# First weights split one stage earlier, S5 sample blocks as columns, MLP sums on GpSimd: one change to a decoder layer

## The chip, the cores and the metric

The kernel runs on one core of a Trainium2 chip. The metric is the device time of one execution in microseconds; the profile is of one profiled execution. TensorE (PE) multiplies, VectorE (DVE), ScalarE (ACT) and GpSimd (POOL) do the elementwise work, SyncE (SP) issues most of the transfers.

## What is computed

One layer of a hybrid decoder for 1024 prompt tokens and 8 x 8 sample tokens (1088 rows) of width 1024. All heads read one normalised input; the MLP is a squared ReLU of width 4096.

```python
D_MODEL, SEQ, DEC_BATCH, DEC_SEQ, D_FF = 1024, 1024, 8, 8, 4096
h = rmsnorm(x, ln1)
x = x + concat[NSA(h), GatedDeltaNet(h), S5(h)] @ w_out
x = x + square(relu(rmsnorm(x, ln2) @ mlp_up)) @ mlp_down
y = rmsnorm(x, ln_f)
```

S5 is a linear recurrence over complex states; the outputs also hold the caches and the new states, `s5re_sample` and `s5im_sample` among them.

## The kernel before

The programs (blocks of instructions with a barrier between them) stand in this order: `feature_and_s5`, `query_projection`, `token_projection`, the delta net, `prompt_attention`, `project_and_mlp`. Every large product is made of three: an operand is split into a rounded part (ScalarE copies it to the rounded type, "hi") and a rest (VectorE subtracts, "lo"), and `triple` (L394 to L396) multiplies hi by hi, lo by hi and hi by lo. So the first product of a projection waits for a load, a ScalarE rounding and a VectorE rest of its first weights; later weight chunks are split while the chunk before is multiplied. `project` does this for the first three programs: `round_weights` on ScalarE (L461), `rest_of_weights` on VectorE (L478), chunk by chunk. Its units are (chunk, column group); hooks `side[...]` run other work at a given unit `u`.

**S5** is such other work, inside the features' 24 units (8 chunks of 3 groups, 24 matmuls each, banks 5 to 7). Tokens are cut in blocks of 8: 128 blocks of the prompt (`NBLK`), 8 of the samples (`NB`), 136 in all (`COLS`). At u=10 `products` (L1133) multiplies 128 block columns of `uT` by `bat` into banks 0 to 3, in 128 calls over 32 rows each; at u=11 taps go to bank 4 (L1099); at u=12 the same 128 calls run again for the 8 sample blocks, into the same banks, after VectorE has read the prompt's sums out (`g_read`). VectorE's `states` (u=9) multiplies the sums by phases (L1020 to L1023), adds, scans (L1031), multiplies back (L1035 to L1041) and signals `h_ready`; `sample_states` (u=13) adds decayed initial states to the sample sums (L1053 to L1056). GpSimd spreads the taps over four quarters in one operation (L826). At u=16 TensorE makes the outputs (L1143, L1148) and waits for all of these.

**Token projection** (`kvp`): its first chunk lies in `uT` since the query projection (`token_raw`), and is split when the program begins.

**project_and_mlp**: output projection, 4 weight chunks of 256 columns by 9 row tiles; the first chunk is split at its beginning (L3132, L3266), then the tiles of the mixed heads (L3201, L3271). Then norm, and the MLP. Its second product works on 16 groups; in 15 of them the product of 2 x 2 blocks is made by seven products instead of eight (`ORDER`), so there are 105 steps (`FAST`), each with 4 units for the step and, in the first six of a group, one "up" unit of the next group. Seven products need sums of blocks: 75 of the hidden values (`sum_left`, L3329) and 75 of the weights (`sum_right`, L3340), all 128x512, made on VectorE at the start of step n for step n+2, then rounded by ScalarE and given a rest by VectorE (L3347, L3353). VectorE also adds every unit's PSUM bank to its target (L3387); a unit waits for the addition eight units before. Targets 1, 4 and 5 are collected in `extra` and folded into the result (`fold`, L3405). The last group is done plainly: 16 units, two sample units; VectorE adds them (L3397), ScalarE squares and roots (L3252, L3254), and VectorE normalises each of the 9 row tiles with one operation (`final_normalise`, L3418).

## Time and profile before

| | |
|---|---|
| median of 3 runs | 1758.08 us (1751.84 to 1761.68) |
| profiled execution | 1756.58 us, span 1754.8 us |
| mean granted clock of TensorE | 0.937 |
| TensorE busy | 1624.0 us, 93% |
| VectorE / ScalarE / GpSimd busy | 1143.7 / 629.3 / 253.7 us |
| MLP loop | 980 to 1705 us of the span |
| after the loop | last 50 us |

All times of rows count from the span's start. A row of the timeline names start, duration, engine, line and operation, then what was written and read; in brackets stands the idle time before it and what ended that. A clock of 1.00 is TensorE's full clock, 0.50 the lower of its two.

### The profile page before, as it was taken

Reading aid. Unit: us, or ns where it says so; the run is one execution under the profiler, and the core shown is the slowest. Engines: PE = TensorE matmul, PEld = TensorE weight load, DVE = VectorE, ACT = ScalarE, POOL = GpSimd, SP = SyncE. Lnnn points to the kernel's source line nnn. Section 1 sums busy time; section 2 is a strip of 40 time slices with the busy share of each in tenths; the row PEclk is TensorE's granted clock in tenths of the full one; section 3 lists DMA queues with packets and bytes.
Section 4 is the critical chain, followed back from the end, with each engine's and each line's share of the span. In section 5 each row is a group of like instructions: output and inputs, shape, how many; then the busy total and the mean of one; then the engine's idle time right before and its main releaser. Section 6 shows DMA issues by size and latency. Waiting matters only on the chain. (4 is left out here: it accounts for less than half of the span.)

```text
span 1754.8 us, 36420 instructions
## 1 busy us (share of the span) xinstructions
PE 1624.0 (93%) x15097; PEld 1464.5 (83%) x15097; DVE 1143.7 (65%) x2285; ACT 629.3 (36%) x1296; POOL 253.7 (14%) x206
## 2 busy tenths in 40 slices
PE   6999889977889878899989999999999999999995
PEld 5998879967778766677789999999999999999984
DVE  5970362125453467677543668888888888888898
ACT  6212232112222236666530433333333333333332
POOL 2010013023121025777700000000000000000000
PEclk7989999978698679999999999999999999999998
DMA  4110112110312010000031111111111111111102
GB/s 151 36 40 1 39 65 99 52 48 3 104 34 70 2 75 2 1 1 2 1 106 45 37 37 49 45 42 48 49 49 49 49 49 49 48 49 49 49 25 102
DMA packets 65854, 81.13 MB, mean 46 GB/s; under 512 B 6826, under 2 KB 48410, under 8 KB 64378
## 3 DMA queue, kind: packets, MB, share of 16 engines
q1 hardware_dynamic: 64906, 77.65, 13.9%
q8 instruction: 121, 1.98, 0.5%
q0 software_dynamic: 784, 1.14, 0.3%
q14 instruction: 43, 0.35, 0.1%
HBM read 70.76 MB, written 10.12 MB: 46 GB/s over the span
## 5 line engine op out<-in xcount | busy, mean ns | idle before, releaser
L394 PE MATMUL ps<-mlp_mix_hi,mlp_w_hi 128*128 128x360 f32 (+1 forms) x768 | 252.3, 329 | 1.3 <-DVE w_lo L3320 1.3
L396 PE MATMUL ps<-mlp_mix_hi,w_lo 128*128 128x360 f32 (+1 forms) x768 | 252.1, 328 | 0.0
L395 PE MATMUL ps<-mixT_lo,mlp_w_hi 128*128 128x360 f32 (+1 forms) x768 | 251.4, 327 | 0.0
L394 PE MATMUL ps<-mlp_w_hi,mlp_a_hi 128*128 128x512 f32 x444 | 174.2, 392 | 2.8 <-DVE w_lo L3353 2.1
L396 PE MATMUL ps<-mlp_w_hi,mlp_a_lo 128*128 128x512 f32 x444 | 175.3, 395 | 0.0
L395 PE MATMUL ps<-w_lo,mlp_a_hi 128*128 128x512 f32 x444 | 175.0, 394 | 0.0
L2883 POOL TENSOR_SCALAR pa_probs<-pa_probs,dg_gate 128x640 f32<-128x640 f32 (+7 forms) x96 | 158.8, 1666 | 86.3 <-DVE dg_gate L2797 86.3
L3178 ACT ACTIVATE mlp_a_hi<-mlp_a_raw 128x512 fp32r<-128x512 f32 x75 | 47.4, 632 | 309.4 <-DVE mlp_a_raw L3329 262.5
L3387 DVE TENSOR_TENSOR x<-x,ps 128x512 f32<-128x512 f32 x240 | 152.7, 683 | 4.3 <-PE ps L396 2.7
L394 PEld LDWEIGHTS ps<-mlp_mix_hi,mlp_w_hi 128*128 128x128 f32 x768 | 144.5, 188 | 5.2 <-DVE w_lo L3320 1.6
L395 PEld LDWEIGHTS ps<-mixT_lo,mlp_w_hi 128*128 128x128 f32 x768 | 144.3, 188 | 3.5
L396 PEld LDWEIGHTS ps<-mlp_mix_hi,w_lo 128*128 128x128 f32 x768 | 144.0, 188 | 0.0
L3387 DVE TENSOR_TENSOR mlp_extra<-mlp_extra,ps 128x512 f32<-128x512 f32 x168 | 107.5, 683 | 15.4 <-PE ps L396 14.9
L2786 DVE CUSTOM_DVE_ANT_0 pa_probs<-ps,prompt_early 128x512 f32<-128x512 f32 (+3 forms) x128 | 69.2, 587 | 54.7 <-PE ps L2684 54.7
L394 PEld LDWEIGHTS ps<-mlp_w_hi,mlp_a_hi 128*128 128x128 f32 x444 | 84.1, 189 | 19.8 <-issue 2.5
L396 PEld LDWEIGHTS ps<-mlp_w_hi,mlp_a_lo 128*128 128x128 f32 x444 | 83.8, 189 | 18.0
L395 PEld LDWEIGHTS ps<-w_lo,mlp_a_hi 128*128 128x128 f32 x444 | 83.8, 189 | 15.5
L2895 ACT ACTIVATE pa_probs<-pa_probs,dg_gate 128x640 f32<-128x640 f32 (+7 forms) x128 | 92.4, 728 | 5.8 <-DVE dg_gate L2786 5.7
L2716 PEld LDWEIGHTS ps<-ident,pa_probs 128*128 128x128 f32 x528 | 58.3, 144 | 38.6 <-issue 34.2
L2716 PE MATMUL ps<-ident,pa_probs 128*128 128x128 f32 x528 | 71.4, 282 | 19.0 <-issue 15.3
L394 PE MATMUL ps<-kvp_whi,h_hi 128*128 128x264 f32 x288 | 83.0, 288 | 6.3 <-DVE kvp_wlo L478 6.3
L3189 ACT ACTIVATE mlp_w_hi<-w_raw 128x512 fp32r<-128x512 f32 x99 | 62.2, 628 | 61.3 <-DVE w_raw L3340 61.0
(533 smaller groups left out, 3702.9 us busy)
## 6 DMA issues: line engine op xcount, KB each, us to landing
w_raw<-in_w_up SPq DMA_DIRECT2D x30, 512.0 KB, 4.3
w_raw<-in_w_down SPq DMA_DIRECT2D x22, 512.0 KB, 4.9
feat_raw<-in_w_feat SPq DMA_DIRECT2D x12, 512.0 KB, 3.5
mlp_down_third<-in_w_down SPq DMA_DIRECT2D x10, 512.0 KB, 4.8
uT<-in_w_token SPq DMA_DIRECT2D x4, 1056.0 KB, 5.0
ck<-in_cache_nsa SPq DMA_DIRECT2D x16, 256.0 KB, 3.5
w_raw<-in_w_out SPq DMA_DIRECT2D x4, 1024.0 KB, 6.1
x<-in_x_prompt SPq DMA_DIRECT2D x4, 1024.0 KB, 8.3
```

The lines of the kernel that those rows point to most:

```text
L394: pe.matmul(out, lhs[0], rhs[0], start=first, stop=False)
L395: pe.matmul(out, lhs[0], rhs[1], start=False, stop=False)
L396: return pe.matmul(out, lhs[1], rhs[0], start=False, stop=last)
L2716: last = pe.transpose(m.ps[:, 4 + st % TURNS, (2 * s + g) * P:(2 * s + g + 1) * P], probs[:, slot(e, g), col:col + P], m.ident[:])
L2786: dve.tensor_tensor_reduce(probs[:, x, col:col + w], m.ps[:, c % RING, :w], table[:, :w], -slope(g, r), nm[:, x, b, k - 1:k] if k else -MF ...
L2883: last = pool.tensor_scalar(probs[:, x, o:o + w], probs[:, x, o:o + w], fac[:, x, b:b + 1], None, ALU.mult)
L2895: act.activation(probs[:, x, o:o + w], probs[:, x, o:o + w], ACT.Exp, bias=nm[:, x, b, pieces(i)[j][1]:pieces(i)[j][1] + 1], scale=-1.0, a ...
L3178: act.activation(a_slot(n)[0], source, ACT.Copy).then_inc(a_hi_made, 1)
L3189: act.activation(b_slot(n)[0], source, ACT.Copy).then_inc(b_hi_made, 1)
L3387: dve.tensor_tensor(dst, dst, bank, ALU.add).then_inc(added, 1)
```

## The change

1. *S5.* `products` runs once, with 136 columns a call for three of the four sums; the fourth has 104 columns in the banks, and its other 32 come from 8 calls over all 128 rows into bank 4 (ScalarE prepares their operand `last` at u=9). `sample_decay` and the sample additions move into `block_sums` at u=9; taps move to u=12, after `g_read`; `states` moves to u=12. The spreading of the taps (GpSimd, L826) is done by four scaled ScalarE copies.
2. *Token projection.* The query projection rounds the first chunk at the end of its unit 8 hook and makes its rest at u=9, into `token_first`; `project` gets `ready=` and skips its first split.
3. *Output projection.* In the last two rounds of `prompt_attention` ScalarE and VectorE split the first chunk in four pieces of 512 each, into `w_first`.
4. *MLP sums.* `sum_left` and `sum_right` move to GpSimd, which runs through all of them on its own, each gated by the product three steps before.
5. *End.* The two folds of `four` go to GpSimd, `one` into the right half goes to step FAST-2. For the first 7 of 9 tiles (`BY_POOL`) ScalarE scales by the inverse root and GpSimd multiplies by the gain.

```diff
+        split = 0 if ready is None else 1
...
+                    if u in begins and c >= split:
+                        pe.wait_ge(lo_made, c + 1 - split)
...
+                    if c < split:
+                        w = [ready[:, x, :].rearrange("p (k n) -> p k n", k=KT) for x in range(2)]
...
+            if u == 9:
+                dve.wait_ge(first_hi, 1)
+                dve.tensor_tensor(m.token_first[:, 1, :], m.token_raw[0], m.token_first[:, 0, :], ALU.subtract).then_inc(first_lo, 1)
...
+                act.wait_ge(m.token_raw[1], 16)
+                act.activation(m.token_first[:, 0, :], m.token_raw[0], ACT.Copy).then_inc(first_hi, 1)
...
+            act.wait_ge(self.ca_made, 1)
+            for q in range(4):
+                last = act.activation(self.last[:, :, q, :], self.uT[:, 1, :, self.HEAD:self.COLS], ACT.Copy, scale=self.quarter[:, q:q + 1])
+            last.then_inc(self.last_made, 1)
...
+            blocks = self.tb.rearrange("p c t (q n) -> p (c t) q n", q=4)
+            for q in range(4):
+                last = act.activation(blocks[:, :, q, :], m.ps[:, 4, :].rearrange("p (a n) -> p a n", n=32), ACT.Copy,
+                                      scale=self.quarter[:, q:q + 1])
+            last.then_inc(self.tb_made, 1)
...
+    def block_sums(self, dve):
...
+        for dst, ri, phase in ((z[:, 0], 0, cs[:, 0]), (tmp[:, 0], 1, cs[:, 1]), (z[:, 1], 1, cs[:, 0]), (tmp[:, 1], 0, cs[:, 1])):
+            for ct in range(2):
+                for src, lo, hi in self.sums_at(ri, ct, prompt):
+                    tt(dst[:, 4 * ct:4 * ct + 4, lo:hi], src, phase[:, 4 * ct:4 * ct + 4, lo:hi], ALU.mult)
+        for ri in range(2):
+            for ct in range(2):
+                for src, _, _ in self.sums_at(ri, ct, sample):
+                    last = tt(self.fin_s[:, 4 * ct:4 * ct + 4, ri, :], src, self.st[:, ri, 4 * ct:4 * ct + 4, :], ALU.add)
...
-            self.products(pe, slice(0, self.NBLK), self.NBLK).then_inc(self.g_prod, 1)
-        if u == 11:
+            self.products(pe).then_inc(self.g_prod, 1)
+        if u == 12:
             pe.wait_ge(self.ca_made, 1)
+            pe.wait_ge(self.g_read, 1)
...
-            self.products(pe, slice(self.NBLK, self.COLS), NB).then_inc(self.gs_prod, 1)
...
+        for c in range(4):
+            ri, ct = c // 2, c % 2
+            n = self.COLS if c < 3 else self.HEAD
+            for t in range(T):
+                for q in range(4):
+                    rows = slice(32 * q, 32 * q + 32)
+                    pe.matmul(ps[:, q, c * self.COLS:c * self.COLS + n], self.bat[rows, ri, T - 1 - t, ct, :],
+                              self.uT[rows, ct, t, 0:n], start=t == 0, stop=t == T - 1, **args)
+        pe.wait_ge(self.last_made, 1)
+        for t in range(T):
+            last = pe.matmul(ps[:, 4, 0:4 * self.REST], self.bat[:, 1, T - 1 - t, 1, :], self.last[:, t].rearrange("p q n -> p (q n)"),
+                             start=t == 0, stop=t == T - 1)
...
+        HI_AT = {(len(UNITS), 1): 0, (len(UNITS), 2): 1, (len(UNITS) + 1, 0): 2, (len(UNITS) + 1, 1): 3}
+        LO_AT = {(len(UNITS), 2): 0, (len(UNITS) + 1, 0): 1, (len(UNITS) + 1, 1): 2, (len(UNITS) + 1, 2): 3}
...
+                        act.wait_ge(fin_inverse, i + 1)
+                        act.activation(m.x2[:n, t, :], m.x2[:n, t, :], ACT.Copy, scale=fin[:n, 3, t:t + 1]).then_inc(fin_scaled, 1)
...
+                def fold_four(c, before):
+                    for t in range(4):
+                        pool.wait_ge(folded, fold_rank(before, t))
+                        pool.wait_ge(added, done("fast", FAST - 4, t, 0))
+                        pool.tensor_tensor(corner(c, t), corner(c, t), extra[:, 1, t, :], ALU.add).then_inc(pool_folded, 1)
+                def final_multiply(i):
+                    t, n = FINAL[i], ROWS[FINAL[i]]
+                    pool.wait_ge(fin_scaled, i + 1)
+                    pool.tensor_tensor(m.x2[:n, t, :], m.x2[:n, t, :], fin_gain[:n, :], ALU.mult).then_inc(y_pool, 1)
...
+                for n in range(FAST):
+                    sum_right(n)
+                    sum_left(n)
+                fold_four((0, 0), "minus 5")
+                fold_four((1, 0), "minus 2")
+                pool.wait_ge(fin_gain_loaded, 16)
+                for i in range(BY_POOL):
+                    final_multiply(i)
...
+                    if n == FAST - 2:
+                        fold("one", (1, 1), one, "+", "minus 2", fast_done(FAST - 2))
...
-                fold("four", (1, 0), four, "+", "minus 2", fast_done(FAST - 4))
-                fold("left four", (0, 0), four, "+", "minus 5", fast_done(FAST - 1))
-                fold("left one", (0, 0), one, "+", "left four", fast_done(FAST - 1))
-                fold("one", (1, 1), one, "+", "minus 2", fast_done(FAST - 1))
+                fold("left one", (0, 0), one, "+", None, fast_done(FAST - 1))
```

How the instructions stand, at three places. First VectorE in S5, before: the last of `states`, then (L1053 on) the sample states; `s_hp` holds the states, `s_fin_s` the sample states' output.

```order
L1038 TENSOR_TENSOR mixT_raw<-mixT_raw,s_cs 128x1024
L1039 MEMSET s_hp 128x16
L1040 TENSOR_TENSOR s_hp<-s_hp,mixT_raw 128x8x128
L1041 TENSOR_TENSOR s_hp<-s_hp,mixT_raw 128x8x128
L1042 COPY s_fin_p<-s_hp 128x16
L1044 COPY s_hp<-s_h 128x16x8
L478 TENSOR_TENSOR fp_wlo<-feat_raw,fp_whi 128x1024
L1053 TENSOR_TENSOR s_st<-s_h,s_ak 128x64
L1054 TENSOR_TENSOR s_st<-s_h,s_ak 128x64
L1055 TENSOR_TENSOR s_st<-s_st 128x64
L1056 TENSOR_TENSOR s_fin_s<-ps,s_st 128x8x8
L1053 TENSOR_TENSOR s_st<-s_h,s_ak 128x64
```

Now, the part from the products on (L1063 phases, L1067 sample additions, L1075 the scan, L1083 back to states):

```order
L1063 TENSOR_TENSOR mixT_raw<-ps,s_cs 128x512 x3
L1063 TENSOR_TENSOR mixT_raw<-ps,s_cs 128x4x104
L1063 TENSOR_TENSOR mixT_raw<-ps,s_cs 128x4x24
L1063 TENSOR_TENSOR mixT_raw<-ps,s_cs 128x512
L1063 TENSOR_TENSOR mixT_raw<-ps,s_cs 128x4x104
L1063 TENSOR_TENSOR mixT_raw<-ps,s_cs 128x4x24
L1063 TENSOR_TENSOR mixT_raw<-ps,s_cs 128x512 x2
L1067 TENSOR_TENSOR s_fin_s<-ps,s_st 128x4x8 x4
L1070 TENSOR_TENSOR mixT_raw<-mixT_raw 128x1024
L1071 TENSOR_TENSOR mixT_raw<-mixT_raw 128x1024
L1075 SCALAR_TENSOR_TENSOR mixT_raw<-s_v,mixT_raw 128x128 x16
L481 TENSOR_TENSOR fp_w<-feat_raw,fp_w 128x1024
```

The sample additions stand before the scan, their decays (L1050 to L1052) ahead of the first row shown, and the weights' rest (L481) between scan and states instead of behind the states.

Second, VectorE in one step of the MLP loop, before (`mlp_a_raw`, `w_raw` are the sums of hidden values and weights, `mlp_a_lo`, `w_lo` the rests):

```order
L3329 TENSOR_TENSOR mlp_a_raw<-mlp_hid 128x512
L3340 TENSOR_TENSOR w_raw<-mlp_down_third,w_raw 128x512
L3320 TENSOR_TENSOR w_lo<-w_raw,mlp_w_hi 128x8x128
L3347 TENSOR_TENSOR mlp_a_lo<-mlp_a_raw,mlp_a_hi 128x512
L3353 TENSOR_TENSOR w_lo<-w_raw,mlp_w_hi 128x512
L3387 TENSOR_TENSOR mlp_extra<-mlp_extra,ps 128x512 x4
```

The same step now, and below it GpSimd's list at the end of the loop and after it (L3336, L3347 sums, L3355 folds, L3360 the last products by the gain):

```order
L3433 TENSOR_TENSOR w_lo<-w_raw,mlp_w_hi 128x8x128
L3439 TENSOR_TENSOR mlp_a_lo<-mlp_a_raw,mlp_a_hi 128x512
L3445 TENSOR_TENSOR w_lo<-w_raw,w_first 128x512
L3479 TENSOR_TENSOR mlp_extra<-mlp_extra,ps 128x512 x4
```

```order
L3336 TENSOR_TENSOR mlp_a_raw<-mlp_hid 128x512
L3347 TENSOR_TENSOR w_raw<-mlp_down_third,w_raw 128x512
L3336 TENSOR_TENSOR mlp_a_raw<-mlp_hid 128x512
L3355 TENSOR_TENSOR x<-x,mlp_extra 128x512 x8
L3360 TENSOR_TENSOR x<-x,mlp_hid 128x1024 x4
L3360 TENSOR_TENSOR x<-x,mlp_hid 64x1024
L3360 TENSOR_TENSOR x<-x,mlp_hid 128x1024 x2
```

The sums are gone from VectorE's step and stand on GpSimd, in a row of their own; 8 folds and 7 products by the gain follow them there.

Third, VectorE at the end, before, from the last additions of the loop:

```order
L3387 TENSOR_TENSOR x<-x,ps 128x512 x4
L3347 TENSOR_TENSOR mlp_a_lo<-mlp_hid,mlp_a_hi 128x512
L3353 TENSOR_TENSOR w_lo<-w_raw,mlp_w_hi 128x512
L3347 TENSOR_TENSOR w_lo<-mlp_hid,mlp_w_hi 128x512
L3353 TENSOR_TENSOR w_lo<-w_raw,mlp_w_hi 128x512
L3358 TENSOR_TENSOR mlp_samp_sum<-mlp_hid 128x64
L3362 TENSOR_TENSOR mlp_samp<-mlp_hid,mlp_samp 128x2x64
L3363 TENSOR_TENSOR mlp_samp<-mlp_samp_sum,mlp_samp 128x64
L3405 TENSOR_TENSOR x<-x,mlp_extra 128x512 x16
L3397 TENSOR_TENSOR x<-x,ps 128x512 x6
L3412 TENSOR_SCALAR mlp_fin<-mlp_fin 128x1
L3417 RECIPROCAL mlp_fin<-mlp_fin 128x1
```

And now, from the folds behind the additions of step FAST-2:

```order
L3495 TENSOR_TENSOR x<-x,mlp_extra 128x512 x4
L3439 TENSOR_TENSOR mlp_a_lo<-mlp_hid,mlp_a_hi 128x512
L3445 TENSOR_TENSOR w_lo<-w_raw,w_first 128x512
L3479 TENSOR_TENSOR x<-x,ps 128x512 x4
L3439 TENSOR_TENSOR mlp_a_lo<-mlp_hid,mlp_a_hi 128x512
L3445 TENSOR_TENSOR w_lo<-w_raw,w_first 128x512
L3439 TENSOR_TENSOR w_lo<-mlp_hid,mlp_w_hi 128x512
L3445 TENSOR_TENSOR w_lo<-w_raw,w_first 128x512
L3450 TENSOR_TENSOR mlp_samp_sum<-mlp_hid 128x64
L3454 TENSOR_TENSOR mlp_samp<-mlp_hid,mlp_samp 128x2x64
L3455 TENSOR_TENSOR mlp_samp<-mlp_samp_sum,mlp_samp 128x64
L3495 TENSOR_TENSOR x<-x,mlp_extra 128x512 x4
```

Four folds stand ahead of the rests of a plain unit (L3439, L3445 behind the first L3495), and four instead of sixteen (the last row) directly ahead of the plain additions.

## Rows read from the trace of the kernel before

**Rows 1.** The page, part 1: busy us, share of the span, instructions.
```profile
PE 1624.0 (93%) x15097; PEld 1464.5 (83%) x15097; DVE 1143.7 (65%) x2285; ACT 629.3 (36%) x1296; POOL 253.7 (14%) x206
```

**Rows 2.** Windows; columns: window, us, busy us of PE, PEld, DVE, ACT, POOL, clock, DMA share, GB/s.
```profile
101.00:113.00 12.00, 12.00 (x259) 11.85 (x258) 11.87 (x24) 0.48 (x1) 0.17 (x1) 0.61 0.01 3
118.00:131.00 13.00, 13.00 (x80) 13.00 (x79) 4.65 (x14) 2.43 (x5) 0.33 (x2) 1.00 0.31 88
259.00:264.00 5.00, 4.77 (x21) 4.77 (x22) 0.17 (x1) 0.00 (x0) 4.93 (x2) 0.50 0.69 225
980.00:1705.00 725.00, 722.41 (x3884) 663.63 (x3884) 608.40 (x975) 268.86 (x497) 0.00 (x0) 1.00 0.14 44
1705.00:1755.00 50.00, 28.03 (x107) 21.54 (x105) 43.11 (x79) 14.38 (x33) 0.00 (x0) 0.80 0.24 90
```

**Rows 3.** Waits of TensorE: us in total, times, longest.
```profile
PE ps L394 <- DVE w_lo L3353: 2.1, 1, 2.1
```

**Rows 4.** Timeline of TensorE, 83 to 133 us (S5).
```profile
83.42 7.43 PE L1133 MATMUL ps<-uT,s_bat 32*128 32x128 f32 x256
...
96.00 0.94 PE L1099 MATMUL ps<-mixT_raw,s_bb 128*32 128x224 f32 x16
...
101.13 11.54 PE L1133 MATMUL ps<-uT,s_bat 32*128 32x8 f32 x256
...
130.81 1.55 PE L1143 MATMUL ps<-uT,s_bat 128*128 128x136 f32 x12
```

**Rows 5.** Timeline of VectorE and of GpSimd, 94 to 122 us (S5).
```profile
94.88 1.22 DVE L1020 TENSOR_TENSOR mixT_raw<-ps,s_cs 128x1024 f32<-128x1024 f32 x1
...
107.10 1.23 DVE L1035 TENSOR_TENSOR s_hp<-mixT_raw,s_cs 128x1024 f32<-128x1024 f32 x1
...
112.91 4.63 DVE L1041 TENSOR_TENSOR s_hp<-s_hp,mixT_raw 128x1024 f32<-128x1024 f32 x1
...
119.14 0.21 DVE L1053 TENSOR_TENSOR s_st<-s_h,s_ak 128x64 f32<-128x64 f32 x1
...
112.83 3.62 POOL L826 TENSOR_TENSOR s_bat<-s_bw,s_quarter 128x2048 f32<-128x2048 f32 x1 [84.05 <-PE ps L1133]
```

**Rows 6.** Timeline of all engines at the two openings.
```profile
254.82 1.96 ACT L461 ACTIVATE kvp_whi<-uT 128x2112 fp32r<-128x2112 f32 x1 [5.84 <-PEq L440]
...
256.81 2.36 DVE L478 TENSOR_TENSOR kvp_wlo<-uT,kvp_whi 128x2112 fp32r<-128x2112 f32 x1 [2.29 <-ACT kvp_whi L461]
...
259.23 0.59 PE L394 MATMUL ps<-kvp_whi,h_hi 128*128 128x264 f32 x1 [6.26 <-DVE kvp_wlo L478]
...
884.75 1.91 ACT L3132 ACTIVATE mlp_w_hi<-w_raw 128x2048 fp32r<-128x2048 f32 x1 [0.28 <-PEq L2668]
...
888.90 1.22 DVE L3271 TENSOR_TENSOR mixT_lo<-mixT_raw,mlp_mix_hi 128x1024 fp32r<-128x1024 f32 x1
...
890.27 0.55 PE L394 MATMUL ps<-mlp_w_hi,mlp_mix_hi 128*128 128x256 f32 x1 [6.45 <-DVE mixT_lo L3271]
```

**Rows 7.** Groups by line and shape, VectorE and GpSimd: busy us, mean ns.
```profile
L3329 DVE TENSOR_TENSOR mlp_a_raw<-mlp_hid 128x512 f32<-128x512 f32 x75 | 51.2, 683 | 2.2 <-ACT mlp_hid L3163 2.2
...
L1799 POOL TENSOR_TENSOR dn_aqkT<-dn_aqkT,dg_upto 128x512 f32<-128x512 f32 x8 | 11.2, 1401 | 0.0
```

**Rows 8.** Timeline of GpSimd and VectorE, 404 to 412 us (delta net).
```profile
406.21 3.12 POOL L1799 TENSOR_TENSOR dn_aqkT<-dn_aqkT,dg_upto 128x512 f32<-128x512 f32 x2
...
408.13 0.41 DVE L2068 TENSOR_TENSOR dn_T<-dn_eye,ps 128x256 f32<-128x256 f32 x1
```

**Rows 9.** Timeline of VectorE and ScalarE, 1705 to 1756 us (the end).
```profile
1713.01 9.71 DVE L3405 TENSOR_TENSOR x<-x,mlp_extra 128x512 f32<-128x512 f32 x16
...
1727.80 1.28 DVE L3418 SCALAR_TENSOR_TENSOR x<-x,mlp_fin,mlp_hid 128x1024 f32<-128x1024 f32 x1
...
1749.71 1.28 DVE L3418 SCALAR_TENSOR_TENSOR x<-x,mlp_fin,mlp_hid 128x1024 f32<-128x1024 f32 x1
...
1725.93 1.06 ACT L3252 ACTIVATE mlp_hid<-x 128x1024 f32<-128x1024 f32 x1 [13.29 <-DVE x L3397]
```

245 lines of the change are left out of this document (131 added, 114 removed).

## The prediction, made before the result was known

> **What bounds the kernel now.** I read the page first: TensorE is busy 93% of the span, VectorE 65%, GpSimd 14% [rows 1]. So time can be won only where TensorE waits or runs at its lower clock, and work moved to GpSimd counts only if VectorE was what TensorE waited for. Then the table of windows, to see which stage leaves room [rows 2]. In the MLP loop (980 to 1705 us) TensorE is busy 722.41 of 725 us at clock 1.00: at most 2.6 us can be won there, whatever VectorE sheds, although VectorE is busy 608 us. In the last 50 us TensorE is busy only 28 us and VectorE 43: VectorE sets that end. In the S5 stretch 101:113 TensorE is busy all the time, but at clock 0.61. Last I read the waits and timelines around the three places that the change touches: S5 [rows 4, 5], the openings of token and output projection [rows 6], the end [rows 9].
>
> The profiled execution took 1756.58 us for a span of 1754.8 us; it lies 1.5 us under the median of three runs, which spread over 9.9 us. I make the sum against the profiled run and add the 1.5 us. Half a per cent, about 8.8 us, is what a measurement of this kernel can tell from no change.
>
> **S5 (sample blocks as columns).** Before, the 128 sample products (8 columns each, 256 instructions) take 11.54 us on TensorE, more than the 7.43 us of the prompt's products with 128 columns [rows 4]: they cost issue, not columns, and the granted clock in 101:113 is 0.61 [rows 2]. The change drops them. The prompt's calls grow from 128 to 136 columns; 8 calls over all 128 rows with 128 columns are added. Six such calls at 136 columns (12 instructions) take 1.55 us [rows 4], so 8 take about 2.0, and the products end near 83.4 + 7.4 + 2.0 = 92.9 instead of 90.9. At clock 1.00, in 118:131, 80 matmuls take 13 us [rows 2], so the 24 of a unit 3.9; units 10 and 11 end near 100.8. The taps, now after unit 11, wait for VectorE to have read the sums out of the bank. VectorE starts on them at 94.88 [rows 5]; six sample operations of 0.21 and a few links come first (1.3), the four products come in ten pieces (5.0), four sample additions follow (0.5): 101.7. So TensorE waits 0.9, does the taps (two groups of 32 columns and two like the last, 0.94 [rows 4]: 2.0) and units 12 to 15 (15.8), and stands before the outputs at 119.5. Before, that was 130.81 [rows 4].
>
> Is the state ready by then? VectorE goes on at 101.7: two additions and the scan (7.5 by rows' starts: 94.88 to 107.10 less the four products), one weight rest 1.2, then the states. These take 107.10 to 118.0 before, of which the operation at 112.91 is 4.63 where its like at 107.10 is 1.23: it started 0.08 after a GpSimd operation of 3.62 us and ended when that had ended plus its own time [rows 5]. The change makes that GpSimd operation into four ScalarE copies, so 3.4 us go: 110.4 + 7.5 = 117.9, skip terms 0.8 later, still before 119.5. **Gain 11.3, less up to 1.5 for a low clock after the new wait: I take 10.5**, bounds 7 and 12.
>
> **Opening of the token projection.** TensorE stands 6.26 us until 259.23, behind a ScalarE rounding (254.82, 1.96) and a VectorE rest (256.81, 2.36) [rows 6], and then runs at clock 0.50 [rows 2]. Both now lie in the query projection, where both engines have idle stretches of that length. What is left is the barrier, seen by ScalarE's start at 254.82. So 259.23 becomes 254.9, 4.3 us. The half clock until 264 costs some 2.4 us of work; a wait of 2.07 us near the end [rows 3] also ends in lower-clock matmuls, so I give back between 0.7 and 2.4. **I take 5.5**, bounds 4 and 6.8.
>
> **Opening of the output projection.** The same chain: rounding of the weights 884.75, 1.91, their rest behind it, the first rest of the mix 888.90, 1.22, TensorE at 890.27 after 6.45 idle [rows 6]. With the weights' parts made in eight pieces in the last two rounds of attention, the mix's rounding starts at 884.75 in their place; with 1.06, as ScalarE's square of as many elements [rows 9], 1.22 and the links, TensorE starts near 887.1. That is 3.1, plus about 1 of low clock. The pieces (some 0.68 each, as the loop's operations of that shape [rows 7]) go where ScalarE and VectorE wait for TensorE's transposes; GpSimd is done there. If a piece delays a copy of the last rounds, up to 2 us are lost. **I take 4**, bounds 2 and 5.
>
> **MLP sums on GpSimd.** 150 sums of 0.683 leave VectorE (102 us); on GpSimd a two-input operation of this shape took 1.40 [rows 7], so some 200 us there, in a loop of 725. Since TensorE is the bound, the gain is at most 2.6 and I take 0. Sums are made two steps ahead (a step is 6.75 us of TensorE), so a longer sum need not be felt; in the first step, where nothing is ahead, 0.5 is lost. **I take -0.5**.
> The row that speaks against this part is again that at 112.91 [rows 5]: a VectorE operation with two inputs in SBUF waits for all of GpSimd's. One that takes an input from PSUM does not: 0.41 inside a GpSimd operation [rows 8]. In the loop four additions a step read PSUM; the weight and hidden rests don't. If each of 150 sums held up one rest for all of its 1.4 us, VectorE would have 608 - 102 + 210 = 716 of 725 us: just under TensorE.
> The Trainium skill ("SBUF — State Buffer", section "Who interferes with whom") states this as a rule: a VectorE instruction with two SBUF inputs and a GpSimd instruction that reads SBUF exclude each other, and the later one blocks fully. The row at 112.91 agrees. By the rule alone, the loop is at the edge; by the row of 408.13 the larger part of VectorE's work there is exempt.
>
> **The end.** VectorE's 16 last folds start at 1713.01 and take 9.71 [rows 9]. Now 8 are on GpSimd, in steps 101 to 104, and 4 move two steps forward, where they put 2.4 before a rest that TensorE waits for already (2.07 [rows 3]): plain units start 2.4 later. VectorE is through 7.3 - 2.4 = 4.9 earlier, ScalarE's first square comes at 1721.0 instead of 1725.93. But seven tiles now go square, variance, root, inverse, scale on ScalarE and the product on GpSimd. From square to multiply took 1.87 (1725.93 to 1727.80), and a scale like the square 1.06: 2.9 a tile, bound by ScalarE; where an addition of VectorE lies between, 3.2. Seven tiles: 21.5; the last two as before, 2.65 each: the last ends at 1747.8 instead of 1751.0. GpSimd's 128x1024 products, at twice 1.40 [rows 7], just keep pace. **I take 3**, bounds -1 and 6.
>
> **Sum.** 10.5 + 5.5 + 4 - 0.5 + 3 = 22.5; 1756.6 - 22.5 = 1734.1; by the median **1735.5 us**. All lower bounds give 1745, all upper ones 1727.
>
> **The rivals.**
> 1. *GpSimd's sums slow the loop* (the other side). Rests are blocked in bursts, the additions behind them free PSUM banks late, TensorE stalls. For: 112.91 in [rows 5]. Against: [rows 8], two steps of lead. It decides once TensorE loses over 1.5 us in each of the 15 groups of seven steps, which takes back all 22.5; blocked by two sums a step (2.8) in the three steps of a group that have two sums, less the 1.2 freed in each, and 0.8 of the slack used, a group loses about 3: 15 x 3.0 = 45, **1780 us**. Chance 0.09; half that loss, 1758, 0.03.
> 2. *VectorE's chain becomes S5's bound.* If the taps' wait and the ten pieces cost twice my estimate, the state is ready at 125 and the gain is 5: **1741**. Chance 0.14. For: only 1.6 us lie between 117.9 and 119.5.
> 3. *The end is ScalarE's.* If scale and square queue behind each other and GpSimd holds up VectorE's last two products, the end gains nothing or loses 1: **1739**. Chance 0.12.
> 4. *The openings open no sooner*: the split waits in the stage before for its load or delays copies there by what it saves: 9.5 less, **1745**. Chance 0.07.
>
> **How the numbers follow.** The forecast has the rest, 0.55. Rivals 2 to 4 and the forecast all end under 1749.3 (faster by over 0.5%), 0.88 together; I take 0.06 off for two of them at once, which lands in the band. Rival 1 is slower with 0.08, in the band for the rest. Faster 0.82, same 0.10, slower 0.08. The range 1725 to 1752 holds the forecast's bounds, rivals 2 to 4 and their overlap; it leaves out rival 1.
>
> **What would show it.** S5: no 8-column products, outputs starting near 120, the second state addition at 1.2. Openings: TensorE's idle about 2 and 3.3 instead of 6.3 and 6.5. Loop: from 960 to 1685 after the shift, TensorE busy over 99%, some rests at 1.3 to 2. End: ScalarE with little idle, last store about 26 after the first square. Wrong if TensorE's busy share of the loop falls under 97%, or the outputs of S5 wait for the state by over 3 us.

## The result, and the profile after

The changed kernel takes **1748.89 us** (median of 9 runs, 1744.64 to 1752.88) against 1758.08 before: ratio 0.9947, 95% interval 0.9927 to 0.9967. It is faster by 9.2 us; the forecast was 22.5. Three more sets of runs of the same kernel, taken beside the experiments, gave 0.9918, 0.9921 and 0.9933, so that over 32 runs it stands at 12.5 us. The profiled execution has a span of 1748.7 us, 6.1 under that of before. The page's part 1 of the changed kernel, the answer to [rows 1]:

```profile
PE 1621.4 (93%) x14857; PEld 1462.4 (84%) x14857; DVE 1048.4 (60%) x2130; ACT 641.4 (37%) x1313; POOL 494.6 (28%) x370
```

VectorE has lost 95 us and GpSimd has gained 241, and TensorE is as busy as before: its 240 fewer matmuls are the 256 of S5's small calls less the 16 of the new ones, which with their weight loads makes 480 instructions. The windows, with the columns of [rows 2]; the first two are the same stretches, the last two begin 6 us earlier than those of before, as the loop does:

```profile
101.00:113.00 12.00, 12.00 (x125) 11.05 (x124) 11.90 (x27) 3.37 (x6) 0.00 (x0) 1.00 0.07 19
118.00:131.00 13.00, 13.00 (x172) 12.31 (x171) 1.96 (x5) 3.58 (x4) 0.00 (x0) 1.00 0.18 47
974.00:1699.00 725.00, 719.61 (x3859) 661.84 (x3858) 525.23 (x820) 266.83 (x491) 219.38 (x156) 1.00 0.14 44
1699.00:1749.00 50.00, 30.72 (x123) 24.54 (x121) 33.43 (x67) 23.26 (x42) 20.87 (x10) 0.81 0.25 95
```

S5 runs at clock 1.00 where it had 0.61. In the loop VectorE is busy 525 us instead of 608 and nothing comes of it; the 2.8 us that TensorE is less busy there lie in its first step and at its end, not between. To see where the time went, the span is cut at TensorE's first products of the three-product pattern (L394), counted from the start of the program; the time from one count to another can be compared between kernels, whatever came ahead. In us:

| stretch (counts of L394) | before | change | forecast | measured |
|---|---|---|---|---|
| S5 (48 to 120) | 63.05 | 51.33 | -10.5 | -11.7 |
| token projection (287 to 575) | 114.70 | 108.11 | -5.5 | -6.6 |
| delta net and attention, up to the first output product (575 to 576) | 523.27 | 533.77 | -3.1 | +10.5 |
| output projection (576 to 816) | 100.74 | 99.86 | -0.9 | -0.9 |
| first MLP step (816 to 888) | 42.25 | 42.93 | +0.5 | +0.7 |
| rest of the loop (888 to 1992) | 654.62 | 654.62 | 0 | 0.0 |
| the end (1992 to the last instruction) | 66.87 | 66.44 | -3 | -0.4 |

(The forecast for the output projection, 4 in all, is split here: 3.1 of idle time before its first product, the rest behind it. Not in the table are the features ahead of S5, 29.3 to 32.1 us in either kernel, and the query projection, counts 120 to 287, 129.5 before and 129.9 now.) Two lines are off: the end, and a stretch of which the change touches only the last rounds.

What went as forecast shows in the rows. TensorE in S5, of the changed kernel, to set beside [rows 4]:

```profile
85.48 7.61 PE L1162 MATMUL ps<-uT,s_bat 32*128 32x136 f32 x256
93.02 2.05 PE L1166 MATMUL ps<-s_hp,s_bat 128*128 128x128 f32 x16
```

With 136 columns instead of 128 the prompt's products take 7.61 us instead of 7.43, the 8 new calls the 2.05 that were reckoned as 2.0, and the 11.54 us of the 8-column calls are gone. VectorE and ScalarE there, beside [rows 5]:

```profile
96.68 5.00 DVE L1063 TENSOR_TENSOR mixT_raw<-ps,s_cs 128x512 f32<-128x512 f32 x10
...
116.65 1.22 DVE L1089 TENSOR_TENSOR s_hp<-s_hp,mixT_raw 128x1024 f32<-128x1024 f32 x1
...
105.08 2.42 ACT L871 ACTIVATE s_bat<-ps,s_quarter 128x512 f32<-128x512 f32 x4 [1.46 <-PE ps L1130]
...
124.23 0.91 ACT L879 ACTIVATE mixT_raw<-ps 128x408 f32<-128x408 f32 x1 [1.18 <-PE ps L1180]
```

The addition that took 4.63 us beside GpSimd takes 1.22 now that ScalarE spreads the taps, and the state is ready at 117.9, as worked out. The two openings, TensorE's first product of each, beside [rows 6]:

```profile
245.47 0.36 PE L394 MATMUL ps<-token_first,h_hi 128*128 128x264 f32 x1 [1.88 <-PEq L442]
...
884.81 0.36 PE L394 MATMUL ps<-w_first,mlp_mix_hi 128*128 128x256 f32 x1 [3.40 <-DVE mixT_lo L3384]
```

6.26 us of idle time became 1.88 and 6.45 became 3.40, where about 2 and 3.3 were expected; the matmul behind takes 0.36 instead of 0.55 to 0.59.

**The end.** Rows of the changed kernel by engine, from the last loop steps to the last tile:

```profile
1669.30 6.29 POOL L3336 TENSOR_TENSOR mlp_a_raw<-mlp_hid 128x512 f32<-128x512 f32 x1
...
1690.75 12.47 POOL L3355 TENSOR_TENSOR x<-x,mlp_extra 128x512 f32<-128x512 f32 x8 [4.90 <-DVE mlp_extra L3479]
...
1669.54 2.49 DVE L3495 TENSOR_TENSOR x<-x 128x512 f32<-128x512 f32 x4
1671.95 2.49 DVE L3495 TENSOR_TENSOR x<-x,mlp_extra 128x512 f32<-128x512 f32 x4
...
1681.71 4.68 DVE L3495 TENSOR_TENSOR x<-x 128x512 f32<-128x512 f32 x4
...
1697.35 1.76 DVE L3439 TENSOR_TENSOR mlp_a_lo<-mlp_hid,mlp_a_hi 128x512 fp32r<-128x512 f32 x1
1699.03 1.77 DVE L3445 TENSOR_TENSOR w_lo<-w_raw,w_first 128x512 fp32r<-128x512 f32 x1
...
1712.61 2.49 DVE L3495 TENSOR_TENSOR x<-x,mlp_extra 128x512 f32<-128x512 f32 x4
...
1718.30 1.06 ACT L3318 ACTIVATE mlp_hid<-x 128x1024 f32<-128x1024 f32 x1 [6.07 <-DVE x L3487]
...
1743.61 1.28 DVE L3511 SCALAR_TENSOR_TENSOR x<-x,mlp_fin,mlp_hid 128x1024 f32<-128x1024 f32 x1
```

GpSimd's sum at 1669.30 takes 6.29 us, where the operation's mean over its 75 is 1.47: eight folds of VectorE, each with both inputs in SBUF, run one behind the other from 1669.54 to 1674.4, and it ends 1.2 after them. Two steps on it is VectorE that is held up (four folds in 4.68 instead of 2.49), and while GpSimd's eight folds run, two of the four rests beside them take 1.76 and 1.77 instead of 0.68. The Trainium skill ("SBUF — State Buffer", section "Who interferes with whom") has this as a rule: a VectorE operation with two SBUF inputs and a GpSimd operation that reads SBUF exclude each other. The trace agrees, and shows what the prediction left out: a run of such operations on VectorE keeps GpSimd out until the run is over, some 5 us for eight. TensorE's waits from 1650 us on, of the changed kernel:

```profile
PE ps L394 <- DVE w_lo L3445: 3.9, 1, 3.9
PE ps L394 <- DVE mlp_extra L3479: 2.9, 1, 2.9
```

and of the kernel before, beside the 2.1 of [rows 3]:

```profile
PE ps L3585 <- DVE x L3397: 3.3, 1, 3.3
...
PE ps L394 <- ACT mlp_hid L3156: 0.8, 1, 0.8
```

The 3.3 us that TensorE stood behind the sixteen folds are gone, but ahead of them it loses 6.8 instead of 2.9. VectorE's last folds (1712.61) start 30.4 us after count 1992 where those of before (1713.01 in [rows 9]) started 25.1 after it: 5.3 later, not 2.4. So the first square comes 36.07 us after 1992 instead of 38.05, that is 2.0 earlier and not 4.9. From there to the end it takes 1.5 longer than before (30.4 against 28.9), where 1.7 was forecast.

### The profile page after: what moved, and what is told of

Same layout as the page of the kernel before. It is cut to its first block and busy times, and to the rows that moved or that the text cites. A ratio compares the mean times of both kernels' runs of the same rounds, so it can differ in the third digit from the quotient of the medians.

```text
span 1748.7 us, 35963 instructions
## 1 busy us (share of the span) xinstructions
PE 1621.4 (93%) x14857; PEld 1462.4 (84%) x14857; DVE 1048.4 (60%) x2130; ACT 641.4 (37%) x1313; POOL 494.6 (28%) x370
## 5 line engine op out<-in xcount | busy, mean ns | idle before, releaser
L394 PE MATMUL ps<-mlp_mix_hi,mlp_w_hi 128*128 128x360 f32 (+1 forms) x768 | 252.9, 329 | 1.9 <-DVE w_lo L3433 1.9
L394 PE MATMUL ps<-w_first,mlp_a_hi 128*128 128x512 f32 x444 | 174.3, 393 | 6.8 <-DVE w_lo L3445 3.9
L396 PE MATMUL ps<-w_first,mlp_a_lo 128*128 128x512 f32 x444 | 175.3, 395 | 0.0
L3479 DVE TENSOR_TENSOR x<-x,ps 128x512 f32<-128x512 f32 x240 | 159.9, 686 | 8.4 <-PE ps L396 7.5
L394 PEld LDWEIGHTS ps<-mlp_mix_hi,mlp_w_hi 128*128 128x128 f32 x768 | 145.1, 189 | 5.8 <-DVE w_lo L3433 2.2
L3336 POOL TENSOR_TENSOR mlp_a_raw<-mlp_hid 128x512 f32<-128x512 f32 x75 | 110.4, 1471 | 117.0 <-issue 71.8
L3347 POOL TENSOR_TENSOR w_raw<-w_raw 128x512 f32<-128x512 f32 x35 | 48.8, 1393 | 289.8 <-PE ps L3633 123.1
L3439 DVE TENSOR_TENSOR mlp_a_lo<-mlp_a_raw,mlp_a_hi 128x512 fp32r<-128x512 f32 x75 | 52.0, 694 | 88.1 <-ACT mlp_a_hi L3245 88.1
L394 PEld LDWEIGHTS ps<-w_first,mlp_a_hi 128*128 128x128 f32 x444 | 84.1, 189 | 22.9 <-issue 4.2
L396 PEld LDWEIGHTS ps<-w_first,mlp_a_lo 128*128 128x128 f32 x444 | 83.9, 189 | 18.1
```

Source lines behind the costliest of these rows:

```text
L394: pe.matmul(out, lhs[0], rhs[0], start=first, stop=False)
L396: return pe.matmul(out, lhs[1], rhs[0], start=False, stop=last)
L3336: pool.tensor_tensor(a_slot(n)[2], hid_block(n, x), hid_block(n, y), SIGN[sign]).then_inc(a_summed, n + 1 - summed["a"])
L3347: pool.tensor_tensor(b_slot(n)[2], down_block(n, x), down_block(n, y), SIGN[sign]).then_inc(b_summed, n + 1 - summed["b"])
L3439: dve.tensor_tensor(lo, source, hi, ALU.subtract).then_inc(a_lo_made, 1)
L3479: dve.tensor_tensor(dst, dst, bank, ALU.add).then_inc(added, 1)
```

## The experiments

Theories, as the expectations name them. **G**: time won ahead is given back in the delta net, because TensorE comes to it with another history. **C**: the delta net's length differs by chance from execution to execution, by its clock. **F**: the delta net is longer because its instructions lie elsewhere in the transfers that bring them, 480 instructions being gone ahead of it. **E1**: VectorE's and GpSimd's folds and scalings bound the end. **E2**: ScalarE's eight tiles do.

**1. Copies, and halves of the change.** after2 and before2 are the two kernels again, with no edit. only_front has the change's parts 1 and 2 alone, only_rest its parts 3 to 5 alone; of the cut, in only_front:

```diff
-                        if (e, n) in HI_AT:
-                            round_first(HI_AT[e, n])
...
-                fold_four((0, 0), "minus 5")
-                fold_four((1, 0), "minus 2")
...
+                round_weights(0)
```

> The changed kernel once more. Between the last product of the token projection and the first of the output projection stands code that the change does not touch (delta net and attention); it took 523.3 us before and 533.8 us after, at a lower granted clock. Theory G (given back): what comes before the delta net decides, so the second profile shows 530 to 537 us again and the time is 1745 to 1753. Theory C (chance): the clock there differs from execution to execution, so the stretch comes out anywhere between 520 and 537 us, as likely near 523 as near 534.

> The kernel before once more, for a second profile. Theory G: the stretch of delta net and attention takes 520 to 527 us again. Theory C: anywhere between 520 and 537 us.

> The kernel before with S5 and the token projection's first split of the change, nothing else. Before the delta net it wins 16 to 18 us in any case. Theory G: 10 to 13 of them are lost again in the delta net, the time is 1750 to 1755. Theory C: it is shorter by the whole 16 to 18, 1740 to 1743.

> The kernel before with the output projection's first split, the sums on GpSimd and the new end; S5 and token projection as before. Theory G: the delta net starts as before and takes as long as before, 520 to 527 us; the time is that of before less about 4, 1752 to 1756. Theory C: the same time, but the stretch of delta net and attention takes anything between 520 and 537 us.

Measured: after2 1743.29 (ratio 0.9918, 0.9892 to 0.9945), before2 1755.16 (0.9972, 0.9951 to 0.9993), only_front 1743.06 (0.9915, 0.9885 to 0.9944), only_rest 1753.3 (0.9975, 0.9948 to 1.0002). Two things follow. A copy of the kernel before came out 0.3% under it: a difference of that size between two sets of runs says nothing, so what follows pools them. And the stretch from 575 to 576 took 521.7 in after2, 523.9 in only_front, 526.2 in before2 and 520.6 in only_rest, against 533.8 in the first profile of the change. Within it TensorE's clock was at its lower level for 171 us in that first profile, against 148 in before and 143 in after2. So the 10.5 us were largely that execution's, as C has it and G does not: only_front has all that is won ahead of the stretch, and it is not longer there; its median lies at C's 1740 to 1743, not at G's 1750 to 1755. But the sum of the changed kernel's other stretches still asks for some 1737 where its runs stand at 1746.

**2. Twice the filler products in the delta net**, in both kernels, and after3, the change once more:

```diff
-                    for _ in range(count):
+                    for _ in range(2 * count):
...
+                keep_busy(L1, 4)
```

> The changed kernel; in the delta net every filler product (keep_busy) is issued twice as often, and 24 are added before its first inversion step. Fillers compute nothing that is used. Theory C says that the delta net's clock, by chance, hides the change's gain: with fillers its low-clock time (143 and 171 us in the two profiles of the changed kernel) falls under 100 us, the stretch between last token product and first output product falls from 522 to 534 to under 515 us. Theory G (what was won before is given back there): the low-clock time is still above that of the kernel before with the same fillers by 10 us or more.

> The kernel before with the same fillers. Theory C: its stretch (which ends 3 us later, by the opening of the output projection) is the same as the changed kernel's within 4 us after taking off those 3, and the two times lie 17 to 22 us apart, as the sum of the parts measured outside the delta net. Theory G: they lie 8 to 12 us apart.

> The changed kernel a third time. Theory C: the stretch of delta net and attention is anywhere between 518 and 534 us, median of the runs 1741 to 1750. Theory G: 528 or more.

Measured: before_busy 1775.32 (1.0089, 1.0062 to 1.0115), after_busy 1749.0 (0.9944, 0.9918 to 0.9971), after3 1742.39 (0.9921, 0.9894 to 0.9948). More work on TensorE gave nothing back: the stretch took 544.3 us in before_busy and 527.0 in after_busy, which is within what the changed kernel has without it. C had put it under 515 us, with less than 100 us of the lower clock; it has 130, and 163 in before_busy. G had asked for more of the lower clock in the changed kernel, and there is less. The two times lie 26.3 us apart, where C had 17 to 22 and G 8 to 12, so this pair bears out neither. (after3's stretch, 524.1 us, fits C, which had 518 to 534, and not G's 528 or more.) Why the same fillers lengthened the stretch by 21 us in one kernel and hardly in the other was not followed up; they too move every later instruction.

**3. after_folds**: VectorE's two runs of folds in steps FAST-6 and FAST-5 go to GpSimd too.

```diff
-                fold_four((0, 0), "minus 5")
-                fold_four((1, 0), "minus 2")
+                fold_pool((0, 0), 0, "-", None, FAST - 6)
+                fold_pool((0, 0), 1, "+", None, FAST - 4)
+                fold_pool((0, 1), 0, "+", "plus 3", FAST - 6)
+                fold_pool((1, 0), 1, "+", "minus 2", FAST - 4)
```

> The changed kernel with two more of the folds (minus 5, five: 8 operations) on GpSimd after its sums, so that VectorE's runs of folds in the steps FAST-6 and FAST-5 are 4 long and not 8. Theory E1: VectorE's runs of operations with two SBUF inputs hold up GpSimd's sums (one of 1.3 took 6.3), TensorE waits 2.94 for that and the end gives 0.4 instead of 3: now that wait is under 1, and from the 1992nd triple product to the end it takes 64 to 65 us instead of 66.4. Theory E2: the end is bound by the tiles' chain over ScalarE alone; it stays at 66 or more.

Measured: 1745.63 (0.9923, 0.9891 to 0.9955), 1992 to the end 66.42, where E1 had put 64 to 65. GpSimd, VectorE and TensorE's wait in it:

```profile
1673.30 24.40 POOL L3358 TENSOR_TENSOR x<-x,mlp_extra 128x512 f32<-128x512 f32 x16
```

```profile
1685.26 6.73 DVE L3500 TENSOR_TENSOR x<-x,mlp_extra 128x512 f32<-128x512 f32 x4
```

```profile
PE ps L394 <- DVE w_lo L3450: 8.6, 1, 8.6
```

The wait of 2.9 is gone, and 8.6 stand in place of 3.9: VectorE's four folds, still between two products, take 6.73 beside GpSimd's sixteen. The wait was moved, not removed.

**4. Empty instructions that did not reach the chip.** before_pad32 and after_pad224 were to move the place of the delta net's instructions by empty TensorE instructions.

```diff
+            for _ in range(112):
+                pe.nop()
```

> The kernel before with 32 empty instructions on TensorE at the very start, where it waits for loads. Theory F: TensorE's instructions come in transfers of 16384 bytes; the changed kernel has 240 products (480 instructions) fewer ahead of the delta net, so that the places where TensorE has to wait for the next transfer (idle ended by issue) lie 16 products earlier there, and cost more: 13.7 to 17 us in the first 265 us of the delta net against 11.0 to 11.4. 32 more instructions move them by as much as 480 fewer do (256 instructions a transfer): issue idle in that stretch is 13.5 or more, the delta net longer, the mean of the runs 1762 to 1767 against 1758. Theory G or C: the places do not matter; issue idle 11, mean 1756 to 1760.

> The changed kernel with 224 empty instructions on TensorE at the very start, which puts the ends of the transfers where the kernel before has them. Theory F: issue idle in the first 265 us of the delta net is 11 to 12 us, the mean of the runs falls from 1746 to 1736 to 1740, 18 to 22 under the kernel before. Theory G or C: it stays at 1744 to 1748 (or 3 us more, if the empty instructions are not covered).

The profiles count as many instructions as without them (36420 and 35963): an empty instruction that raises no semaphore had been left out of the program. The two tell nothing of F and are further sets of the kernels themselves: 1758.19 (0.9999, 0.9977 to 1.0022) and 1746.8 (0.9933, 0.9910 to 0.9957).

**5. The place of the instructions, in both senses.** The same with a semaphore raised by each, 32 ahead of the kernel before, and 224 ahead of the changed kernel (the lines shown; before_shift32 has 16 and 16). The DMA queue that brings TensorE's instructions, before:

```profile
q8 instruction: 121, 1.98, 0.5%
```

That is 121 transfers of 16384 bytes, and the trace has 30935 instructions of TensorE, so one brings 256 (the last is not full). 480 fewer and 224 more therefore put the delta net's instructions back to the places within a transfer that they have before, and 32 more alone move those of before to where the change has them.

```diff
+            for _ in range(112):
+                pe.nop().then_inc(pads, 1)
             norm.spread_gain(pe)
+            for _ in range(112):
+                pe.nop().then_inc(pads, 1)
```

> The kernel before with 32 empty instructions more on TensorE, each raising a semaphore nobody waits for, at the program's opening: every later TensorE instruction lies 32 places further in the instruction stream. Theory F (the delta net is a little longer in the changed kernel because TensorE's instruction transfers, 16384 bytes each, now end at other products of it): the idle time of the kind issue on TensorE in the first 265 us of the delta net rises from 11.0-11.4 us (three runs that kept the old place) to 13.5 or more, and the median lies at 1762 to 1767 against 1758. Theory C (chance of the clock and of the execution): issue idle stays within 10.5-12.5 us and the median within 0.3% of before, 1753 to 1763.

> The changed kernel with 224 empty instructions at TensorE's opening: the 480 product instructions that the change removes ahead of the delta net and these 224 make 256 fewer, as many as one instruction transfer holds, so that the delta net's instructions lie in their transfers as in the kernel before. Theory F: issue idle in the first 265 us of the delta net falls from 13.7-17.0 us (five runs of the changed place) to 11-12, and the median from about 1746 to 1736-1741. Theory C: issue idle stays at 13.5 or more or moves without the time, median 1743 to 1750. [...]

Measured: before_shift32 1765.75 (1.0053, 1.0028 to 1.0078), 9 us slower than before by nothing but 32 empty instructions; its opening is 0.4 us later. after_shift224 1759.44 (1.0012, 0.9992 to 1.0032); its first feature product comes at 52.8 instead of 30.2 to 30.6 us, so 22.3 of it are the opening's, and 1737 are left. The idle time of TensorE for which the profile shows no releaser ("issue"), taken here as waiting for instructions, in the first 265 us of the delta net, the longest rows, of the kernel before, of the changed kernel, of before_shift32:

```profile
PE ps L2239 <- issue: 3.5, 1, 3.5
PE ps L2297 <- issue: 2.4, 2, 1.4
PE ps L2251 <- issue: 1.6, 1, 1.6
```

```profile
PE ps L2351 <- issue: 5.2, 6, 1.7
PE ps L2354 <- issue: 5.2, 2, 4.0
PE ps L2329 <- issue: 4.7, 4, 1.6
```

```profile
PE ps L2306 <- issue: 4.6, 4, 2.2
PE ps L2331 <- issue: 4.4, 2, 3.8
PE ps L2328 <- issue: 3.0, 5, 1.4
```

L2351 and L2354 of the change are L2328 and L2331 of before_shift32: the small products of the delta net's solve (32x32), and the longest of the waits now falls among them, 3.8 to 4.0 us. In the kernel before the longest is L2239, a transposition, and those two lines (L2319 and L2322 there) wait 0.7 at most. All such rows together make 11.0 us before, 17.0 in the change and 14.7 in before_shift32; after_shift224 has 12.4, with its longest at L2239's place again. For before_shift32 both numbers of F held and C's did not; for after_shift224 the waits fell to just over F's range, and the time is F's only after a subtraction.

The traces show more than these sums. When all recorded instructions of TensorE are numbered from 0, every one of the 211 waits of this kind over 0.3 us in this stretch, in all 20 profiles, stands ahead of an instruction whose number leaves 193 or 194 when divided by 256. They fall once in a transfer's worth of instructions, at one place, whatever instruction stands there; what the shifts change is which one that is.

**6. The end once more.** after_folds2 is after_folds with the last run of folds back behind its product; after_ends is that, with the last scalings dealt out in turn:

```diff
-        BY_POOL = 7
+        ON_POOL = (0, 2, 4, 6)
+        ON_DVE = tuple(i for i in range(TILES) if i not in ON_POOL)
```

> As after_ends, with the scalings left as the changed kernel has them (GpSimd tiles 0 to 6). Theory E1, first half (folds): TensorE's waits of 2.94 us at the second last and of 3.85 us at the last products shrink, 1992 to the end 64-66 us. If the scalings by GpSimd in a row are what holds the end, 66.0-66.8 us here and less only in after_ends. Theory E2: 66.0-66.8 us in both.

> The changed kernel with its last sums shared otherwise: of the six folds ahead of the last product, four runs of four on GpSimd, the last one on VectorE right behind its product, and of the last scalings GpSimd takes tiles 0, 2, 4 and 6 and VectorE 1, 3, 5 and 7. Theory E1 (the end is bound by VectorE's folds between products and by GpSimd's 7 x 2.4 us of scalings in a row): the stretch from the last-but-one counted product to the end falls from 66.4 to 62-65 us, and the median by 1.5 to 4 us against the changed kernel. Theory E2 (the end is bound by ScalarE's eight tiles, 2.8-3.1 us each, and by the last store): 66.0 to 66.8 us, no change of the median.

Measured: after_folds2 1744.82 (0.9936, 0.9904 to 0.9968), after_ends 1742.78 (0.9921, 0.9897 to 0.9945). From 1992 to the end: 66.0 and 65.8 against 66.4. TensorE's waits from 1650 us on in after_ends:

```profile
PE ps L394 <- DVE w_lo L3451: 3.1, 2, 2.4
PE ps L3673 <- DVE x L3493: 0.8, 1, 0.8
PE ps L394 <- DVE x L3493: 0.7, 1, 0.7
```

ScalarE and VectorE at the end of it, the first square and the last tile:

```profile
1716.95 1.06 ACT L3319 ACTIVATE mlp_hid<-x 128x1024 f32<-128x1024 f32 x1 [9.16 <-DVE x L3493]
...
1742.08 1.28 DVE L3517 SCALAR_TENSOR_TENSOR x<-x,mlp_fin,mlp_hid 128x1024 f32<-128x1024 f32 x1
```

TensorE waits 4.8 instead of 6.8, 3.9 of it ahead of the first square, and yet that square comes 35.6 us after 1992 instead of 36.1. The gain was spent in the same place: VectorE's last folds start 27.5 us after 1992 instead of 30.4, but there are eight again, not four, and they end at 32.4 instead of 32.9. The last tile ends 26.4 after the square, against 26.6 with seven scalings on GpSimd and 25.1 before. E1 falls but for half a microsecond; E2's 66.0 to 66.8 is what came, or nearly. In the changed kernel ScalarE starts the first eight tiles 2.9 to 3.2 us apart, the chain of square, root, inverse and scale, as forecast; before, the last five came 2.65 to 3.0 apart, with the whole product on VectorE. Seven tiles on GpSimd or four came to 2.9 us a tile on the mean, so it isn't GpSimd that sets these 26 us; which link of the chain does was not isolated.

**7. The place put back more cheaply, a control, and the end.** 56 small products of four instructions each, in TensorE's idle times of the opening, make 224; 64 make 256, a whole transfer, and leave the place as the change has it. ends_small56 is after_ends with the 56. ends_empty224 is after_ends with 224 empty instructions spread over idle times up to the query projection.

```diff
+                pe.matmul(m.ps[:, 7, 0:8], m.ident[:], m.ident[:, 0:8], start=True, stop=True)
...
+            small_products(pe, 28)
...
+                if t >= 2:
+                    small_products(pe, 4)
```

> The changed kernel with 56 small products (128x8, result unused) in TensorE's idle times of the opening: 4 instructions each, 224 in all, so that the delta net's instructions lie in their transfers as in the kernel before, without the 22.3 us that 224 empty instructions cost at the opening in after_shift224. Theory F: start to the first feature product within 1.5 us of the changed kernel's 30.2-30.6, issue idle in the first 265 us of the delta net 10.5-12.5 us, median 1735 to 1741 (1746 less the 9 us that before_shift32 lost). Theory C: 1743 to 1750, whatever the issue idle is.

> The control: 64 small products at the same places, 256 instructions, as many as one transfer holds, so that the delta net's instructions lie where the changed kernel has them. Theory F: issue idle 13.5-17 us and median 1742 to 1750, as the changed kernel, 5 to 10 us above after_small56. If the small products themselves do it (the clock at the opening, a delay), it equals after_small56 within 2 us, and F falls.

> after_ends (last folds on GpSimd in runs of four, last scalings in turns on GpSimd and VectorE) with the 56 small products of after_small56. Theory F and E1 together: 1.5 to 3 us below after_small56, 1733 to 1739. Theory C: 1740 to 1747, as after_ends.

> The better end of after_ends, with the delta net's instructions put back to the place that they have in the kernel before by 224 empty instructions, spread over TensorE's idle times ahead of it: 44 and 50 around the spread of the gain (idle 4.6 and 5.2 us), 82 between the turns of the opening (idle 0.97 to 1.8 us each), 48 at the first query product (idle 4.8 us). At the 0.10 us that one took in after_shift224 they fill these idle times; the first feature product comes 0 to 3 us later than the changed kernel's 30.2-30.6. Theory F: issue idle 10.5-12.5 us in the first 265 us of the delta net, and a median of 1734 to 1740, against 1742.8 of after_ends. Theory C: 1742 to 1747.

Measured: after_small56 1744.63 (0.9905, 0.9873 to 0.9938), after_small64 1745.91 (0.9929, 0.9903 to 0.9954), ends_small56 1741.66 (0.9895, 0.9868 to 0.9921), ends_empty224 1740.63 (0.9902, 0.9866 to 0.9937). The waits for instructions went as F has it: 10.9, 14.6, 11.8 and 10.5 us. The rows of after_small64, the control, as before the three longest:

```profile
PE ps L2364 <- issue: 4.4, 2, 3.7
PE ps L2339 <- issue: 4.1, 4, 1.4
PE ps L2361 <- issue: 3.6, 4, 1.4
```

The times did not reach what F promised: after_small56 lies in C's 1743 to 1750 and ends_small56 in C's 1740 to 1747, and ends_empty224 falls between F's 1734 to 1740 and C's 1742 to 1747. The means cost more than was reckoned. A small product took 0.43 us in a row of 28 (0.34 in the row of 36), and the first feature product came 5.1 us (56) and 6.4 us (64) late. An empty instruction took 0.15 us, as they follow one another in the trace, and not 0.10, which was worked out from a delay that idle time had partly covered. In ends_empty224 TensorE stood at two places for 44 and 48 of them, where 4.6 and 4.8 us had been idle:

```profile
PE ps L374 <- issue: 9.9, 1, 9.9
PE ps L394 <- issue: 9.8, 1, 9.8
```

so that 2.8 us are lost at the opening and 5.0 at the query projection. Its profiled execution, at 1728.6 the shortest of all, had 509.4 us from 575 to 576, with 123 us of the lower clock. With the delay of its opening taken off, after_small56 comes to 1739.5, within F's range. But the control, after_small64, then comes to 1739.5 too, and F had asked for 5 to 10 us between them: by the expectation of after_small64, times within 2 us (they are 1.3 apart) speak against F. The two intervals are wide enough that 5 us are not excluded either. In time, this pair does not bear F out.

**All kernels together.** From the mean of each kernel's runs, scaled by those of before on the same chip to 1758.7 (the mean of before over all of them), the profiled span outside the stretch from 575 to 576 is taken off. What is left is an estimate of that stretch over the runs, with the clock's chance in it:

| delta net's instructions at the places of before | waits for instructions, us | estimate, us |
|---|---|---|
| before, before2, before_pad32 | 11.0, 11.2, 10.5 | 527.2, 520.8, 527.1 |
| only_rest, after_shift224 | 11.4, 12.4 | 522.8, 523.8 |
| after_small56, ends_small56, ends_empty224 | 10.9, 11.8, 10.5 | 523.6, 522.5, 519.8 |
| **mean of 8** | **11.2** | **523.4** |

| at the places of the change | waits, us | estimate, us |
|---|---|---|
| after, after2, after3, after_pad224 | 17.0, 13.7, 15.9, 15.3 | 533.9, 528.1, 528.1, 532.7 |
| before_shift32, only_front | 14.7, 14.7 | 536.9, 527.5 |
| after_folds, after_folds2, after_ends, after_small64 | 16.3, 12.2, 13.9, 14.6 | 531.0, 533.2, 527.2, 524.9 |
| **mean of 10** | **14.8** | **530.4** |

The groups lie 7.0 us apart, at scatters of 2.6 and 3.8 (standard deviations), 1.5 us by the standard error of the difference; of the second table only after_small64 lies clearly under the highest of the first. F is borne out in the waits, by kernels of both texts on both sides; in time by before_shift32 and by this estimate. Two things belong beside the estimate. The change's opening of the output projection lies inside the stretch and is 3.05 us shorter in five kernels of the first table and in eight of the second; allowed for, the groups lie 7.4 apart. And the stretches as the profiled executions have them, one for each kernel, have means of 522.9 and 525.2, 2.3 apart at a standard error of 2.6, and show nothing by themselves. The waits account for 3.6 of the 7.0. The rest is not located: single profiled executions of one kernel differ by more (522 to 534 us in the change), the clock being low for 143 to 171 us of the stretch.

## Why the prediction was off

- **S5** was forecast at 10.5 and measured 11.7, by the steps named: small calls cost issue, the clock is 1.00 with them gone, the state's 4.63 goes with GpSimd's operation. The wait of 0.9 ahead of the taps did not come, and the allowance of 1.5 for a low clock was not needed.
- **Token opening**: 5.5 forecast; 4.4 measured in the idle time and 0.6 to 2.2 behind it.
- **Output opening**: 4 forecast; 3.05 in idle time and 0.9 behind it. In the last 20 us ahead of it TensorE has the same single wait of 2.0 us as before, so no copy of the last attention rounds held it up.
- **MLP sums**: 0.5 lost forecast, 0.6 to 0.7 measured, and a loop equal to the hundredth. Rival 1 is out: single sums beside single rests, two steps ahead, cost TensorE nothing.
- **The end failed**: 0.4 instead of 3. The step "ScalarE's first square comes at 1721.0 instead of 1725.93", 4.9 earlier, gave 2.0: the last folds start 5.3 us later and not 2.4, behind a new wait of TensorE of 2.9, because folds of VectorE in a run kept GpSimd's sums out and those sums and folds of GpSimd held up VectorE. The second part, seven tiles at about 3 us, was right. Rival 3 (the end is ScalarE's, 1739) named what came, a gain of nothing, but its reason, the chain of tiles, is the part that ran as forecast.
- **The larger failure is a term that the sum does not have.** "10.5 + 5.5 + 4 - 0.5 + 3" takes the delta net for unchanged since its code is. The 480 instructions that S5 lost ahead of it moved its own within their transfers. The waits for them grew by 3.6 us, which the traces show; the whole cost is some 7 us by the estimate over the runs and 9 in before_shift32, while the control of experiment 7 does not show it in time; what makes up the other half stays open. In the profiled execution the stretch came out 10.5 us longer where 3.1 less was forecast; a large part of that is the chance of one execution. Without this and with the end as it came, the terms make 1758 - 21 = 1737, near the forecast of 1735.5.
- The prediction left little room for chance: two sets of runs of the changed kernel came out 5 us apart (0.9947 and 0.9918). Its bounds of 1745 and 1727 are counted from the profiled execution; by the median they are 1746.6 and 1728.8.

The best versions of the study are ends_small56 and ends_empty224, 0.9895 and 0.9902, some 17 to 18 us under before and an estimated 5 to 6 under the changed kernel's pooled 0.993. Their intervals overlap with those of the change.

## What to carry to other kernels

When a change removes or adds many instructions ahead of a stretch of short products, look in that stretch for waits with no releaser before and after, even if its code is the same: here 32 empty instructions cost 9 us (5 to 14 by the interval). GpSimd's 150 sums, which read SBUF, cost TensorE nothing in the loop, where single sums met single rests; ahead of a wait of TensorE, don't put a run of two-input SBUF operations on the one while the other has work that is due. And a wait next to the end that is cleared shows only if the chain behind it is shorter than the wait.

## What the runs showed of the hardware

- TensorE's instruction transfers (256 instructions each) start 3.3 to 7.7 us apart between 470 and 520 us of the kernel before, and one takes 0.9 to 1.9 us there. TensorE's waits without a releaser, up to 4.0 us among short products, stand at one place of each 256 instructions, in all 211 cases over 0.3 us.
- A run of eight VectorE operations with two SBUF inputs stretched a GpSimd operation of 1.3 us to 6.29; 16 folds on GpSimd stretched four of VectorE's from 2.49 to 6.73.
- An empty TensorE instruction that raises a semaphore took 0.15 us, a 128x8 product 0.34 to 0.43 in a row; an empty instruction that raises none was not in the program that ran.
